# Output projection: the second norm's reciprocal root on GpSimd (add, pow) in place of ScalarE's Ln and Exp

### What is the reference?

```python
def rmsnorm(x, g):
    xf = x.astype(jnp.float32)
    y = xf * lax.rsqrt(jnp.mean(xf * xf, axis=-1, keepdims=True) + EPS)
    return (y * g.astype(jnp.float32)).astype(x.dtype)
...
        mix = jnp.concatenate([fox_o, mlstm_o], axis=-1) @ w_out[l]
        x = x + gt1 * rmsnorm(mix, g_post_mix[l])          # first norm of this stage

        h = rmsnorm(x, g_pre_ffn[l]) * (1.0 + sc2) + sh2   # second norm of this stage
        u = causal_dwconv(h @ w_up[l], ffn_conv_w[l], ffn_conv_b[l])
```

### What was edited?

GpSimd takes the second norm's root: it adds EPS to the mean of squares, waits for that, and raises it to the power -0.5 from a column NH. Its loop gets a 17th iteration; in iteration t it makes the root of tile t and then the addition of tile t-1. ScalarE keeps the square of X1, now with a junk output of its own (JK2), and drops the second Ln and Exp.

```diff
--- before.py
+++ after.py
@@ -1245,6 +1245,8 @@
                 HB = [sbt(ph, f"hbC{i}", 1024, BF16) for i in range(3)]
                 JK = sbt(ph, "jkC", 1024, BF16)
                 SS = sbt(ph, "ssC", 64, F32)
+                NH = sbt(ph, "nhC", 2, F32)
+                JK2 = sbt(ph, "jk2C", 1024, BF16)
                 s_xt = [sem(f"dma_xtC{i}") for i in range(4)]
                 s_xs = [sem(f"dma_x1s{i}") for i in range(3)]
                 s_ops = sem("pe_oproj")
@@ -1254,8 +1256,8 @@
                 s_xm = sem("dve_mix")
                 s_x1 = sem("dve_x1")
                 s_sq2 = sem("act_sq2")
-                s_ln2 = sem("act_ln2")
-                s_rs2 = sem("act_rstd2")
+                s_rs2 = sem("pool_rstd2")
+                s_ve = sem("pool_mean_eps")
                 s_h0 = sem("dve_h0")
                 s_hbp = sem("pool_hb")
                 s_tp = sem("pe_htrans")
@@ -1271,13 +1273,25 @@
 
                 def pool_c():
                     pool.wait_ge(s_bc, 64)
-                    for t in range(16):
-                        pool.wait_ge(s_h0, t + 1)
-                        if t >= 3:
-                            pool.wait_ge(s_tp, t - 2)
-                        pool.tensor_tensor(HB[t % 3][:], H0[t % 2][:], BC[2][:], ALU.add).then_inc(s_hbp, 1)
-                        if 6 <= t < 10:
-                            pool_wu(t - 6)
+                    pool.memset(NH[:, 0:1], -0.5).then_inc(s_ve, 1)
+                    for t in range(17):
+                        if t < 16:
+                            pool.wait_ge(s_sq2, t + 1)
+                            pool.tensor_scalar(SS[:, 48 + t: 49 + t], SS[:, 16 + t: 17 + t], EPS, None,
+                                               ALU.add).then_inc(s_ve, 1)
+                            pool.wait_ge(s_ve, t + 2)
+                            pool.tensor_tensor(SS[:, 48 + t: 49 + t], SS[:, 48 + t: 49 + t], NH[:, 0:1],
+                                               ALU.pow).then_inc(s_rs2, 1)
+                        if t:
+                            pool_hb(t - 1)
+
+                def pool_hb(t):
+                    pool.wait_ge(s_h0, t + 1)
+                    if t >= 3:
+                        pool.wait_ge(s_tp, t - 2)
+                    pool.tensor_tensor(HB[t % 3][:], H0[t % 2][:], BC[2][:], ALU.add).then_inc(s_hbp, 1)
+                    if 6 <= t < 10:
+                        pool_wu(t - 6)
 
                 def sp_c():
                     sp.wait_ge(s_ym, 64)
@@ -1341,12 +1355,10 @@
                             act_ot(15)
                         if 1 <= t < 17:
                             act.wait_ge(s_x1, t)
-                            act.activation(JK[:], X1[(t - 1) % 3][:], AF.Square, scale=1.0 / 32,
+                            if t >= 2:
+                                act.wait_ge(s_sq2, t - 1)
+                            act.activation(JK2[:], X1[(t - 1) % 3][:], AF.Square, scale=1.0 / 32,
                                            accum_out=SS[:, 16 + t - 1: 16 + t]).then_inc(s_sq2, 1)
-                            act.wait_ge(s_sq2, t)
-                            act.activation(SS[:, 47 + t: 48 + t], SS[:, 15 + t: 16 + t], AF.Ln, bias=kcol[:, 0:1]).then_inc(s_ln2, 1)
-                            act.wait_ge(s_ln2, t)
-                            act.activation(SS[:, 47 + t: 48 + t], SS[:, 47 + t: 48 + t], AF.Exp, scale=-0.5).then_inc(s_rs2, 1)
                         if t >= 3:
                             act.wait_ge(s_tp, t - 2)
                             act.activation(AP(BIGA, 16384, (t - 3) * 128, [[2048, 8], [1, 128]]),
```

### What does the profiler show before the change?

One profiled execution on the slowest core, in us unless ns is written; L12 is line 12 of the kernel. 1 busy time (PEld: TensorE's weight loads), 2 busy tenths in 40 slices (PEclk: granted clock), 3 DMA queues, 4 the chain that ended last, 5 costly groups with the idle time before them and its releaser, 6 DMA issues.

```text
span 1019.1 us, 17608 instructions; the slowest of 8 cores (1005.0 to 1019.1 us)
## 1 busy us (share of the span) xinstructions
PE 914.6 (90%) x6070; PEld 467.8 (46%) x6070; DVE 565.2 (55%) x746; ACT 535.6 (53%) x867; POOL 297.0 (29%) x283
## 2 busy tenths in 40 slices
PE   0499999989989878967898999999999999999996
PEld 0244556766744453444443444444444444444443
DVE  6345631121227587967886687777777776222222
ACT  2266358998954664455896554454454444211111
POOL 5000012210003751572464345544344442000000
PEclk9999999998989989998998999999999999999999
DMA  9985028780014103043893344444222221243331
GB/s 180 200 178 126 2 36 135 116 139 12 2 32 124 22 2 42 1 64 87 250 252 136 55 81 83 74 83 79 46 32 42 37 37 62 72 135 106 101 124 63
DMA packets 36165, 87.87 MB, mean 86 GB/s; under 512 B 3696, under 2 KB 3984, under 8 KB 35824
## 3 DMA queue, kind: packets, MB, share of 16 engines
q0 software_dynamic: 21456, 41.59, 26.2%
q1 hardware_dynamic: 14624, 45.15, 13.9%
HBM read 111.12 MB, written 16.79 MB: 126 GB/s over the span
## 4 chain that ended last, share of the span: by engine, by line
PE 69%; DVE 9%; ACT 6%; issue 6%; DMA 4%; another core or an unknown queue 4%; POOL 1%; DVEq 0%; ACTq 0%; SPq 0%; POOLq 0%
PE ps L1436 30%; PE ps L1512 15%; PE ps L449 6%; PE ps L884 4%; DVE sb_WOR L1108 3%; PE ps L356 3%; PE ps L466 3%; PE ps L364 2%; DMA sb_VA<-wada 2%; ACT sb_jkC L1334 1%; PE ps L1321 1%; DVE sb_Ym L1182 1%; ACT sb_jkC L1344 1%; DVE sb_WOR L1111 1%
## 5 line engine op out<-in xcount | busy, mean ns | idle before, releaser
L1436 PE MATMUL ps<-sb_BIGA,sb_AR 128*128 128x512 bf16 x1408 | 306.9, 381 | 2.3 <-ACT sb_BIGA L1352 1.3
L1469 DVE SCALAR_TENSOR_TENSOR sb_AR<-ps,sb_smalls,sb_AR 128x1024 f32<-128x1024 f32 (+2 forms) x176 | 225.3, 1283 | 84.4 <-ACT sb_AR L1445 75.2
L1436 PEld LDWEIGHTS ps<-sb_BIGA,sb_AR 128*128 128x128 bf16 x1408 | 138.0, 98 | 170.1 <-issue 6.5
L1445 ACT ACTIVATE sb_AR<-ps,sb_smalls 128x1024 f32<-128x1024 f32 x88 | 105.7, 1204 | 148.2 <-PE ps L1436 140.2
L1512 PE MATMUL ps<-sb_wd,sb_G 128*128 128x512 bf16 x704 | 152.1, 379 | 0.0
L554 ACT ACTIVATE sb_ptf<-ps 128x512 bf16<-128x512 f32 (+1 forms) x288 | 136.1, 807 | 7.1 <-PE ps L449 5.2
L1408 POOL TENSOR_TENSOR sb_G<-sb_AR 128x2048 bf16<-128x2048 f32 x22 | 99.7, 4531 | 77.4 <-DVE sb_AR L1469 69.6
L449 PE MATMUL ps<-sb_AR,sb_KZ 128*128 128x512 bf16 (+1 forms) x320 | 106.9, 354 | 1.2 <-ACT sb_VA L489 0.9
L1512 PEld LDWEIGHTS ps<-sb_wd,sb_G 128*128 128x128 bf16 x704 | 68.9, 98 | 83.1
L466 PE MATMUL ps<-sb_VA,sb_ptf 128*128 128x65 bf16 x1088 | 81.2, 195 | 3.2 <-issue 2.7
L1548 DVE SCALAR_TENSOR_TENSOR sb_BIGA<-ps,sb_ssE,sb_BCE 128x1024 f32<-128x1024 f32 x16 | 20.5, 1284 | 110.1 <-ACT sb_ssE L1541 110.1
(11 more groups left out here) (177 smaller groups left out, 1108.1 us busy)
## 6 DMA issues: line engine op xcount, KB each, us to landing
sb_AR<-wup POOLq DMA_DIRECT2D x44, 256.0 KB, 4.0
sb_wa<-wada POOLq DMA_DIRECT2D x36, 256.0 KB, 5.1
sb_OT<-xT SPq DMA_DIRECT2D x4, 2048.0 KB, 17.1
sb_xtC<-x SPq DMA_DIRECT2D x16, 512.0 KB, 6.0
x1s<-sb_x1C SPq DMA_DIRECT2D x16, 512.0 KB, 6.7
sb_BIGA<-x1s SPq DMA_DIRECT2D x16, 512.0 KB, 4.7
out<-sb_BIGA SPq DMA_DIRECT2D x16, 512.0 KB, 3.7
sb_FW<-wfm POOLq DMA_DIRECT2D x24, 256.0 KB, 6.5
```

Source lines behind the costliest of these rows:

```text
L1436: ii = pe.matmul(PS[up_base(w) + blk], W[w % 4][:, kc * 128:(kc + 1) * 128], hblk(kc, blk), start=(kc == 0), stop=(kc == 7))
L1445: act.activation(ACC[w % 3][:, hf * 1024:(hf + 1) * 1024], PSALL[:, o + hf * 1024: o + (hf + 1) * 1024], AF.Identity, bias=smalls[:, C_FCB ...
L1469: dve.scalar_tensor_tensor(ACC[w % 3][:, lo:hi], PSALL[:, o + lo - sh: o + hi - sh], smalls[:, C_FCW + ch * 3 + tap: C_FCW + ch * 3 + tap ...
```

### What were the times without the change?

| | |
|---|---|
| time, median of 3 | 1016.11 us (1015.76 to 1017.95) |
| profiled execution: time, span | 1020.7 us, 1019.1 us |
| busy: TensorE, VectorE, ScalarE, GpSimd | 914.6, 565.2, 535.6, 297.0 us |
| chain that ended last, by engine | PE 69%, DVE 9%, ACT 6% |
| second norm, mean of one: square, accumulator read, Ln, Exp | 1042, 187, 295, 203 ns |

### Did it help?

The edit cost 1.6% of the run time.

The changed kernel takes 1032.87 us (median; 1032.1 to 1034.61) against 1016.2: ratio 1.0164 [1.0142, 1.0187], 16.7 us slower. The profiled execution took 1032.93 us, its span 1031.4.

The account below looks back on a forecast made before the run. Bound: a two-tile loop through GpSimd's addition in the output projection, 5.1 us a tile where 4.33 was. 8.5 us over tiles 4 to 15 and 1.4 later, sum +10: 1026 us, 8 in 10 between 1021 and 1032.

Parts of the forecast that it names:

- TensorE's path runs through GpSimd's addition: Output projection: TensorE starts tile t-2's transposes 0.26 us after GpSimd's addition ends, and only then the matmuls of tile t+2.
- The loop over two tiles: Output projection: addition start 3.45, addition 2.35, transposes 0.26, then 0.45, matmuls 3.62, semaphore 0.1: 10.2 us, 5.1 a tile.
- TensorE's clock: Matmuls of a tile in the output projection were counted at 3.62 us at most; no clock change was mentioned.
- the root's duration: GpSimd's two one-column operations per tile, with the semaphore between them, were estimated at 0.5 us, pow being unmeasured.
- the prediction's own slope: The sum moves by 6.5 us for each us by which GpSimd's root differs from 0.5.
- The end of the stage: The last transposes before the next stage come 1.4 us later, by the same addition.
- The way to the other side: With the addition off TensorE's path, ScalarE's 0.5 us a tile gives back 3 us: 1013 us; chance of faster 0.05.

### Why the direction was right and the size too small

The main cause of the measured outcome is the order on GpSimd. Put ahead of the addition of tile t-2, the root of tile t-1 makes that addition wait for ScalarE's square of X1 of t-1, and through transposes and matmuls this closes a loop over two tiles. Its turn was 10.73 us, 5.37 a tile where 4.33 was. The wait alone, added to the kernel before with Ln and Exp left on ScalarE, gave turns of 9.86 us and cost 8.0 us of the 16.7.

The prediction's sum was 8.5 us for the longer loop and 1.4 us for a later end of the stage, together +10. In the traces of the slowest cores the loop's part grew by 13.2 us (47.7 to 60.9, from the fifth square of a mix to the sixteenth), of which 3.4 are TensorE's lower clock, the end by 2.6, and the start, which the sum did not have, by 1.0.

**That TensorE's path runs through GpSimd's addition: right.** The prediction put the transposes 0.26 us behind the addition. In the changed kernel they wait 22.0 us for it, 8.7 before.

**The loop over two tiles: right in form.** The prediction summed its members to 10.2 us; the chain of waits shows the same members in the same order at 10.73. Nearly all of the difference lies ahead of the addition, which starts 3.98 us after the square of the mix and not 3.45. Three measured turns, the wait alone 9.86, with the root 10.73, with a second pow 11.38, rise by about what was put on GpSimd: 0.87 for the root's 0.93, and 0.65.

**The first step that failed: TensorE's clock was left out, 3.4 us.** The prediction counted matmuls as 3.6 us at most throughout, with no reason given. While TensorE waits for the addition, 2.4 us or more every other tile, its clock falls in some turns, and the next 16 matmuls take 5.15 us instead of 3.47. The windows of the kernel after show it (window; its length, then busy time and instructions of TensorE, weight loads, VectorE, ScalarE, GpSimd; then granted clock, DMA share, GB/s):

```profile
492.50:499.00 6.50, 4.06 (x24) 1.95 (x24) 5.41 (x4) 5.63 (x12) 3.09 (x3) 1.00 0.78 197
499.00:502.00 3.00, 2.77 (x16) 1.43 (x17) 2.83 (x3) 1.71 (x3) 2.01 (x3) 0.76 0.77 295
502.00:503.50 1.50, 1.50 (x5) 0.49 (x4) 1.50 (x2) 0.00 (x0) 1.09 (x1) 0.50 0.07 27
503.50:505.00 1.50, 1.50 (x10) 0.75 (x9) 0.67 (x1) 0.00 (x0) 0.00 (x0) 0.84 0.92 120
```

TensorE stood idle for 2.52 us up to its transposes at 499.23. The granted clock is 1.00 up to there, then 0.50 in the middle of the block, the lower of its two levels (1.2 GHz), and then it comes back. This happens twice in the stage on seven cores and three times on the eighth, 1.68 us each: 3.4 us. In the kernel before it does not happen between the first square and the sixteenth on five cores, and one to three times on the others. The Trainium skill's page "TensorE: Matmul & The Clock Gate", section "What's actually happening", says that the clock has these two levels and that idleness brings the lower one; the trace agrees, with 0.50 behind the idle stretch. But not every such wait is followed by a slow block: on the same core 3.09 us of waiting, up to 488.44, were followed by matmuls at the higher level. Which turns are hit stays open.

That the waiting brings the slow blocks was tested. Four unused matmuls a tile, put where TensorE waits, removed every slow block behind the fifth tile's and made the kernel 4.4 us faster (3.9 in the traces), although they are work and nothing else. Of this 1.8 us lie in the stage, one slow block of two on seven of the eight cores; the other, the fifth tile's own, stayed on them. The rest lies behind the stage, where five cores began the up projection at the full clock. In the kernel before only one core of eight did so, so that part is in the main a gain beside the 16.7 us and no share of them.

**The second step that failed: the root's duration, too low.** The prediction estimated 0.5 us for add and pow with a semaphore between, from the constant part of two-input additions (0.18 us). It is 0.93: the add 0.22, the pow 0.57 on a single column, the rest semaphores. By the prediction's own slope, 6.5 us for each us of root, that is 2.8 us. The slope came from the loop's 5.5 turns and one more root at the end. It was low too: with the unused matmuls in both kernels, a second pow, 0.65 us, made the stage 5.1 to 5.3 us longer, 8 us for each us, since the root stands once more at the start of the stage.

**The end of the stage and its start: half counted.** The prediction had the last transposes 1.4 us later, and on the profiled core they were 2.6 later (2.3 to 2.6 over the cores). It left out the start, where the fifth square follows the fourth 1.4 us later, less 0.4 us that the first four gain.

Together, by the stage's length: before, on cores without a slow block, 68.2 us; with the wait alone, on the three cores without one, 76.2; with wait and root, on the one core without one (it had the unused matmuls), 81.5; the changed kernel with two slow blocks 85.0. So the wait is worth 8.0 us, the root 5.3 and the clock 3.4, together 16.7 or 16.8. The 81.5 is from a single core, but two slow blocks taken off the 85.0 of the others leave the same, 81.6.

**The way to the other side, ScalarE's freed time: named as the rival, and too large even so.** The prediction gave it 3 us if the addition were off the path. With the second root left out altogether, on no engine, tiles came 4.22 us apart instead of 4.33 and the time did not fall (ratio 1.0015 [1.0003, 1.0028]). Taking 0.5 us a tile from ScalarE only hands the limit to the path through H0 (VectorE's scaling of X1), the addition and the transposes.

**A false lead: VectorE's H0.** It rose from 1366 to 2207 ns, 13.5 us in all, close to the loss. It isn't the cause. With the addition put ahead of the root H0 was back at 1284 ns and the kernel still 11.0 us slower than before; there a loop over one tile, 5.03 us, had taken the other's place. With the unused matmuls H0 took 2419 ns and the kernel was faster. The chain of waits of the changed kernel never passes through it in the stage, since the square of X1 starts when ScalarE has done the root of the mix, over 1 us after X1 is ready.

### What carries over to other kernels?

When work moves to an engine that serves the critical path in order, ask first what it will wait for and what stands behind it in the queue: a wait for a later tile ahead of an earlier tile's work can close a loop over tiles, and the price then follows from the whole loop's length, not from the added instruction. Sum the loop member by member with semaphores, and allow for a matmul engine that can lose its clock once it waits, which made a delay of 13 us into one of 17 here. Removing work from the engine that shows no idle time is worth next to nothing when the next path is 0.1 us a tile behind, so price the removal against that path and not against the work.

### What did the runs show of the hardware that was not expected?

GpSimd's pow on one column of 128 partitions took 0.57 us, its add of a constant 0.22.

VectorE's H0, which has two inputs in SBUF, hardly proceeds beside GpSimd's addition. Timeline of the kernel after:

```profile
530.45 2.33 POOL L1292 TENSOR_TENSOR sb_hbC<-sb_h0C,sb_BC 128x1024 bf16<-128x1024 f32 x1
...
530.97 2.90 DVE L1384 SCALAR_TENSOR_TENSOR sb_h0C<-sb_x1C,sb_ssC,sb_BC 128x1024 f32<-128x1024 f32 x1
```

It starts at 530.97, and ends at 533.87, 1.09 us behind the addition's end at 532.78. On all eight cores, the 15 of 16 that overlapped ended 1.08 to 1.09 us behind the addition, wherever in it they had started; alone the operation takes 1.27. The addition stays at 2.34 us. The sum that makes X1, with one input in PSUM and one in SBUF, takes 1.22 us beside the addition as well as alone. The Trainium skill's page "SBUF — State Buffer", section "Who interferes with whom", says that an operation of VectorE with two SBUF inputs contends with GpSimd's reads and one with a single SBUF input does not; these rows agree.
